# The last feed-forward step: weight preparation moved from before Silu and product to behind them

## The edit

In step 10, the last one, both engines prepare two units past `in10` (the two of `down8`) instead of four (`down8` and `down9`) before Silu and product. The two units of `down9` are prepared behind the rounding and remainder of hidden block 9, and the two of `down10` behind those of hidden block 10; before, all four stood ahead of the rounding and remainder of block 10. TensorE's program and the loads are unchanged.

```diff
@@ block.scalar @@
             for f in range(FFN_STEPS + 1):
                 if f < FFN_STEPS:
-                    ahead(f"in{f}", FFN_AHEAD)
+                    ahead(f"in{f}", FFN_AHEAD if f < FFN_STEPS - 1 else 2)
                     group_done(act, f"in{f}")
...
                 if f == FFN_STEPS - 1:
+                    round_until(LAST[f"down{f - 1}"])
+                elif f == FFN_STEPS:
                     round_until(UNITS - 1)
@@ block.vector @@
             for f in range(FFN_STEPS + 1):
                 if f < FFN_STEPS:
-                    ahead(f"in{f}", FFN_AHEAD)
+                    ahead(f"in{f}", FFN_AHEAD if f < FFN_STEPS - 1 else 2)
                     dve.wait_ge(silu_ready, f + 1)
...
                 if f == FFN_STEPS - 1:
+                    split_until(LAST[f"down{f - 1}"])
+                elif f == FFN_STEPS:
                     split_until(UNITS - 1)
```

## The program it belongs to

```python
h2 = rmsnorm(x, norm2_g[layer])
g, u = jnp.split(h2 @ w_ffn_in[layer], 2, axis=-1)      # 1024 -> 2 x 2816
x = x + (jax.nn.silu(g) * u) @ w_ffn_down[layer]        # 2816 -> 1024
...
return rmsnorm(x, norm_f_g)
```

## Baseline

| | before |
|---|---|
| time, median of 3 (lowest to highest) | 447.38 us (446.77 to 447.73) |
| profiled execution: time / span of its slowest core | 445.89 / 444.3 us |
| spans of the 8 cores | 442.3 to 444.3 us |
| busy share: TensorE / VectorE / ScalarE | 95% / 75% / 65% |
| HBM read | 102.90 MB, 233 GB/s over the span |
| TensorE busy, 430.1 to 431.7 us, core 0 | 0.43 of 1.60 us |
| TensorE busy, 431.7 to 437.7 us, core 0 | 6.00 of 6.00 us |

### Its profile

One profiled execution on the slowest core, in us unless ns is written; L12 is line 12 of the kernel. 1 busy time (PEld: TensorE's weight loads), 2 busy tenths in 40 slices (PEclk: granted clock), 3 DMA queues, 4 the chain that ended last, 5 costly groups with the idle time before them and its releaser, 6 DMA issues.

```text
span 444.3 us, 5970 instructions; the slowest of 8 cores (442.3 to 444.3 us)
## 1 busy us (share of the span) xinstructions
PE 421.5 (95%) x2248; PEld 351.3 (79%) x2248; DVE 333.6 (75%) x449; ACT 286.6 (65%) x403; POOL 21.5 (5%) x36
## 2 busy tenths in 40 slices
PE   0998999999999999999999999999999999999984
PEld 0986897897878787888888888889887788888863
DVE  1638779784559596786956676973999999988794
ACT  3558658838914186464747666855857987877783
POOL 1110000000200000210211000100000000000000
PEclk9999999999999999999999999999999999999998
DMA  7999999795722100004718999995999999999961
GB/s 209 258 343 335 329 322 301 244 342 174 225 61 88 47 8 2 30 1 144 283 12 306 286 296 330 339 303 183 277 338 333 351 299 333 339 340 305 330 252 47
DMA packets 29372, 103.81 MB, mean 234 GB/s; under 512 B 3616, under 2 KB 3744, under 8 KB 29344
## 3 DMA queue, kind: packets, MB, share of 16 engines
q1 hardware_dynamic: 27504, 97.66, 67.4%
q10 hardware_dynamic: 1152, 4.19, 3.0%
q0 software_dynamic: 688, 1.58, 1.3%
HBM read 102.90 MB, written 0.52 MB: 233 GB/s over the span
## 4 chain that ended last, share of the span: by engine, by line
PE 73%; DMA 9%; DVE 9%; ACT 4%; SPq 3%; issue 2%; ACTq 0%; DVEq 0%
PE ps L609 15%; DMA raw<-wstream 9%; PE ps L563 8%; PE ps L919 8%; PE ps L564 8%; PE ps L565 8%; DVE wbuf L1373 5%; PE ps L586 3%; PE ps L588 3%; PE ps L587 3%; PE ps L932 2%; ACT wbuf L1045 2%; PE ps L1008 2%; PE ps L1010 2%; PE ps L620 2%; PE ps L1009 2%
## 5 line engine op out<-in xcount | busy, mean ns | idle before, releaser
L1373 DVE TENSOR_TENSOR wbuf<-raw,wbuf 128x1024 fp32r<-128x1024 f32 x170 | 202.3, 1231 | 37.2 <-ACT wbuf L1045 36.9
L1045 ACT ACTIVATE wbuf<-raw 128x1024 fp32r<-128x1024 f32 x170 | 172.0, 1056 | 43.4 <-DMA raw<-wstream 30.8
L563 PE MATMUL ps<-wbuf,h_hi 128*128 128x512 f32 x168 | 67.5, 402 | 3.1 <-DVE wbuf L1373 2.6
L564 PE MATMUL ps<-wbuf,h_hi 128*128 128x512 f32 x168 | 65.6, 391 | 0.0
L565 PE MATMUL ps<-wbuf,h_lo 128*128 128x512 f32 x168 | 65.6, 390 | 0.0
L609 PE MATMUL ps<-ht_hi,wbuf 128*128 128x512 f32 (+3 forms) x256 | 60.0, 356 | 0.0
L609 PEld LDWEIGHTS ps<-ht_hi,wbuf 128*128 128x128 f32 x256 | 44.3, 188 | 6.7
L563 PEld LDWEIGHTS ps<-wbuf,h_hi 128*128 128x128 f32 x168 | 31.5, 188 | 13.5 <-DVE wbuf L1373 6.3
L609 PE MATMUL ps<-ht_lo,wbuf 128*128 128x512 f32 (+3 forms) x128 | 37.4, 373 | 0.0
L565 PEld LDWEIGHTS ps<-wbuf,h_lo 128*128 128x128 f32 x168 | 31.5, 188 | 6.8
L564 PEld LDWEIGHTS ps<-wbuf,h_hi 128*128 128x128 f32 x168 | 31.6, 188 | 5.7
(11 more groups left out here) (249 smaller groups left out, 698.2 us busy)
## 6 DMA issues: line engine op xcount, KB each, us to landing
raw<-wstream SPq DMA_DIRECT2D x162, 512.0 KB, 10.2
xt_raw<-xt SPq DMA_DIRECT2D x8, 512.0 KB, 19.1
x_all<-xtok ACTq DMA_DIRECT2D x8, 512.0 KB, 5.2
raw<-xblk SPq DMA_DIRECT2D x8, 512.0 KB, 9.3
x_raw<-x3t SPq DMA_DIRECT2D x4, 256.0 KB, 8.1
x_sub<-xtok SPq DMA_DIRECT2D x2, 512.0 KB, 21.1
x<-xtok SPq DMA_DIRECT2D x1, 512.0 KB, 7.3
gain_sb<-gain SPq DMA_DIRECT2D x1, 512.0 KB, 8.4
```

The costliest lines, as they stand in the source:

```text
L563: pe.matmul(dst, x_hi[:, k, :], w_lo[:, kk, :], start=first, stop=False)
L564: pe.matmul(dst, x_hi[:, k, :], w_hi[:, kk, :], start=False, stop=False)
L1045: act.activation(rounded_or_low[WHI[u]][:, :], raw[RAW[u]][:, :], ACT.Copy).then_inc(rounded, 1)
L1373: dve.tensor_tensor(rounded_or_low[RAW[u]][:, :], raw[RAW[u]][:, :], rounded_or_low[WHI[u]][:, :].bitcast(F32), ALU.subtract).then_inc(spl ...
```

## Expected

TensorE was taken to set the time at the kernel's end, except for one hole before the last transpose. Closing it, less new waits, takes 1.3 us off 447.4: 446.1 us, between 445.2 and 447.1.

## Measured

Faster: a run takes 0.58% less time than it did.

| | before | after |
|---|---|---|
| time, median of 6 (lowest to highest) | 447.36 us (446.21 to 447.73) | 444.35 us (443.65 to 445.13) |
| ratio after / before, 95% interval | | 0.9942 (0.9924 to 0.9961) |
| profiled execution: time / span | 445.89 / 444.3 us | 444.46 / 442.9 us |
| spans of the 8 cores in it | 442.3 to 444.3 us | 439.6 to 442.9 us |

The medians differ by 3.0 us, the ratio makes it 2.6 us (1.7 to 3.4). The two profiled executions differ by 1.43 us only. Eight executions of the experiments, at 461 to 499 us, in which two or four cores of one die ran at a mean granted clock of 0.82 to 0.93 (three of the kernel before, one of the changed kernel, four with filler), are left out of all numbers.

The account below looks back on a forecast made before the run.

Parts of the forecast that it names:

- The new waits: TensorE at the down matmuls, waiting for splits moved behind Silu and product: 0.2 to 0.4 us in all.
- The feared wait of 0.3 us at every down unit: Slower case: postponed splits stall TensorE 0.3 us or more per down unit, clock falls; about 448.4 us, slower with 0.08.
- the slowest core counts, and there core 0's gain sets the sum: Whole kernel: cores like core 3 gain 3 us, but core 0, keeping about 1.2 us, decides the time.
- the sum: Whole kernel time: 447.4 us less 1.3 is 446.1 us.
- another microsecond: Core 3, behind its 2.06 us hole: granted clock of 0.58 for 2.5 us costs another microsecond.

Follow-up runs that it names:

- filler: Kernel before with five extra, unread matmuls of 512 columns on TensorE behind down8: 445.58 against 446.51 us, ratio 0.9974; on a further chip ratio 0.9977.

## Looking back

### Why the prediction was too small

**The mechanism held.** The forecast said that TensorE's transpose of the last hidden block waits for the product, that the product stands behind two weight units in the order of ScalarE and VectorE, and that moving these behind it closes the hole, TensorE's idle time ahead of the transpose. All of it shows: the hole was 1.33 to 2.22 us on the eight cores and is 0.0 on all of them after. That is the main cause of the gain. On a chip with a low clock, where ScalarE had done its units 2.2 to 2.8 us before the last gate/up matmul released Silu, the old kernel had no such hole on any core. Between an execution of the old kernel in which no core's clock fell in the tail and the new one, the stretch from the last gate/up matmul to the last down matmul shrinks from 10.86 to 9.25 us in the mean, 1.6 us. Moving one unit instead of two gave the same stretch, 9.26 us, with a hole of 0.21 us left in the mean.

**The new waits held.** Forecast were 0.2 to 0.4 us for splits that come later; on the core that ended last the first matmul of the last down step waits 0.2 us, and core 1 lost 0.5 us there, the most of the eight. The feared wait of 0.3 us at every down unit, with a fall of the clock, did not come; the clock in the tail was 1.00 on all eight cores.

**The step that failed** is "the slowest core counts, and there core 0's gain sets the sum". Core 0 ended last in the one profiled execution, and its gain was nearly as forecast: 1.06 us in the tail against about 1.2 (the sum then took off 1.3), and 1.43 us between the two profiled executions. But this execution, 445.89 us, was quicker than each of the six timed ones (446.21 to 447.73 us); core 0 had the smallest hole of the eight, 1.33 us against a mean of 1.76, and kept its clock. The forecast took the gain of the core with the smallest hole, in a quick execution, off a median that lay 1.5 us higher. In its place the runs show 2.6 us (1.7 to 3.4) off the time, and even the mean core gains more than 1.3: its span fell by 1.76 us (442.40 to 440.64) where both kernels ran on one chip.

**What the sum left out** was the clock, as a part of the time of the slowest core. The forecast saw it on core 3, priced it at another microsecond and set it aside. On three of eight cores of that profile the granted clock fell to 1.2 GHz behind the hole, for eight matmuls, which cost each of these cores 1.6 us. The price was low because it was read from a window of 2.5 us, and the fall went on into the next one (0.67 for 2.0 us). "TensorE: Matmul & The Clock Gate" of the Trainium skill, in the part on the HAM clock gate, says that the default state is throttled and activity releases the throttle; the trace agrees on that core, with 0.58 granted behind a hole of 2.2 us and 1.00 in the same stretch once the hole is gone. Over 59 executions of the old kernel on two chips, 68 of 472 cores had a mean clock of 0.993 or less, the mark of such a fall, and their spans were 1.7 us longer than the others (444.14 against 442.41 us). That is one core in seven, but the time is the maximum of eight, and such a core was the last one in 22 of the 59 (once level with another). With the hole closed or filled the mark is rare, 4 of 392 cores, so it comes nearly always from the hole. With five matmuls put into the hole, and the order of the other engines as before, 1 core of 160 had such a clock, and that one lost it at 90 to 100 us; the kernel took 1.2 us less on one chip (0.3 to 2.0) and 1.0 us less on another (0.3 to 1.7). So TensorE's idleness in the hole brings the falls, and filling it makes the kernel faster although the product is not prepared earlier by any edit. How much of that time is the clock is not shown, as the hole was also somewhat shorter in the profiled execution with the filler.

**What stays open** is the split of the 3.0 us. Repeated later the change took 1.7 us (0.8 to 2.6) against 2.6 us (1.7 to 3.4) by the ratio in the first measurement. The new kernel's median was alike, 444.35 and 444.15 us; the old kernel's was 447.36, 446.51 and 445.94 us in three measurements. So the excess over the hole's 1.6 us lies in how late the old kernel's slowest core was. On two chips the executions of the old kernel in which no core had a low mean clock had a median of 445.68 and 445.69 us, and all its executions 446.58 and 445.94 us: by this estimate the falls add 0.9 us to the median on one chip and 0.25 us on the other. On the latter, executions in which such a core ended last were no longer than the rest (445.85 against 446.10 us). For the timed executions of the first measurement the clocks of single cores are not known, and how many had fallen there cannot be said. By arithmetic alone, the mean core's 1.6 us off 447.36 us would have given 445.8 us, and a clock fall of 1.6 us on the last core besides 444.2 us; measured were 444.35 us, but no run shows that the last core had fallen.

### What to carry to other kernels

Where the metric is the slowest of several cores, read the wait that a change removes on every core, and set the gain by the mean or by the core that usually ends last; check first where the profiled execution lies among the timed ones. A hole of TensorE near the end can cost more than its length, so price the matmuls behind it by the granted clock of their stretch. When a dependent small operation stands behind bulk preparation in an in-order engine, move only as much as makes it arrive in time: here one unit of two sufficed.

### What the hardware showed that was not expected

- A hole of about the same length does not always bring the clock down: it fell after holes of 2.04, 2.12 and 2.22 us in one execution, and stayed at 1.00 after one of 2.20 us in another. "TensorE: Matmul & The Clock Gate" of the Trainium skill, in the part on the HAM clock gate, says of the way up that its point differs from run to run; these rows show the like of the way down.
- Five matmuls whose result is thrown away, put where TensorE would idle, made the kernel 1.0 to 1.2 us faster (both intervals begin at 0.3 us), with a lower clock on 1 core of 160 instead of 68 of 472.
- One chip ran all that it was given at medians of 467 to 469 us, with mean clocks of 0.90 to 0.96 on its cores, against medians of 444 to 447 us in the other measurements. The old kernel had no hole there: TensorE was late enough for the product to be ready.
